# Transposes by DMA through memory instead of by TensorE, and no weight products on GpSimd, in a gated bidirectional encoder block

**Profiler page.** How to read it: one execution, slowest core, us unless ns; L and a number is a source line. 1 busy time by engine, 2 the same in 40 slices (tenths; PEclk the granted TensorE clock), 3 DMA queues, 4 the chain that set the end, 5 groups by cost and what they waited for, 6 DMA issues and landing times.

```text
span 1657.9 us, 29823 instructions; the slowest of 8 cores (1643.7 to 1657.9 us)
## 1 busy us (share of the span) xinstructions
PE 1490.8 (90%) x11492; PEld 1082.4 (65%) x11492; DVE 937.8 (57%) x1345; ACT 811.6 (49%) x1197; POOL 100.5 (6%) x97
## 2 busy tenths in 40 slices
PE   5759859998988889899957999999999999999997
PEld 0336527666656666677746777777777778777775
DVE  1235818888888888788842445444334543444443
ACT  1325516665655565666633454444545444455542
POOL 1000000121122222000000000000000000000000
PEclk9879979999999999999988999999999999999999
DMA  9993845863343443222693233222235332323311
GB/s 268 186 157 77 193 121 107 190 216 133 145 159 128 141 158 116 86 109 94 219 306 124 90 128 128 102 104 91 82 128 178 128 123 82 110 86 111 122 51 52
DMA packets 64429, 220.74 MB, mean 133 GB/s; under 512 B 10070, under 2 KB 10070, under 8 KB 58270
## 3 DMA queue, kind: packets, MB, share of 16 engines
q1 hardware_dynamic: 45856, 179.52, 30.5%
q0 software_dynamic: 18432, 39.30, 12.7%
HBM read 165.28 MB, written 81.27 MB: 149 GB/s over the span
## 4 chain that ended last, share of the span: by engine, by line
PE 69%; DVE 14%; DMA 7%; issue 4%; ACT 4%; another core or an unknown queue 1%; DVEq 0%; SPq 0%; ACTq 0%; POOL 0%; POOLq 0%
PE ps L660 27%; PE ps L653 13%; PE ps L530 12%; PE ps L523 9%; DMA W<-w_ada 3%; DMA W<-w_in 2%; DVE hT L1118 2%; DVE Cf L1080 1%; DVE tmm L1257 1%; DVE xn L1107 1%; DVE Cb L1080 1%; PE ps L552 1%; DVE T L1233 1%; DVE vsn L1188 1%
## 5 line engine op out<-in xcount | busy, mean ns | idle before, releaser
L530 PE MATMUL ps<-hT,W 128*128 128x256 bf16 x3072 | 363.8, 280 | 20.6 <-DMA W<-w_in 17.6
L530 PEld LDWEIGHTS ps<-hT,W 128*128 128x128 bf16 x3072 | 306.8, 100 | 71.2 <-issue 22.2
L523 PE MATMUL ps<-W,hT 128*128 128x512 bf16 x1024 | 239.6, 388 | 24.4 <-DVE T L1066 11.0
L660 PE MATMUL ps<-hT,W 128*128 128x256 bf16 x2048 | 231.4, 273 | 2.2 <-DVE wsT L1249 2.2
L660 PEld LDWEIGHTS ps<-hT,W 128*128 128x128 bf16 x2048 | 199.6, 98 | 28.7 <-issue 2.6
L523 PEld LDWEIGHTS ps<-W,hT 128*128 128x128 bf16 x1024 | 99.5, 100 | 144.6 <-issue 43.3
L1288 DVE SCALAR_TENSOR_TENSOR qk<-qk,ps 128x1024 f32<-128x1024 f32 x32 | 39.1, 1221 | 266.1 <-PE ps L660 266.1
L844 ACT ACTIVATE vb<-ps 128x1024 bf16<-128x1024 f32 x32 | 32.7, 1023 | 189.5 <-PE ps L523 189.4
L653 PE MATMUL ps<-W,vb 128*128 128x512 bf16 x512 | 117.0, 382 | 6.0 <-DVE T L1233 3.1
L653 PE MATMUL ps<-W,hT 128*128 128x512 bf16 x512 | 115.7, 379 | 3.1 <-DVE tmm L1257 3.1
L660 PE MATMUL ps<-Cf,W 128*128 128x256 bf16 x1024 | 117.0, 273 | 0.0
(11 more groups left out here) (164 smaller groups left out, 2291.5 us busy)
## 6 DMA issues: line engine op xcount, KB each, us to landing
xt<-x SPq DMA_DIRECT2D x48, 512.0 KB, 6.9
s_qk<-qk SPq DMA_DIRECT2D x16, 1024.0 KB, 4.3
gu<-s_qk SPq DMA_DIRECT2D x16, 1024.0 KB, 4.9
W<-s_wst SPq DMA_DIRECT2D x7, 2048.0 KB, 9.9
W<-w_in POOLq DMA_DIRECT2D x5, 2048.0 KB, 52.9
W<-w_ada SPq DMA_DIRECT2D x8, 1024.0 KB, 16.9
s_hts<-hT SPq DMA_DIRECT2D x16, 512.0 KB, 2.8
s_v<-vb SPq DMA_DIRECT2D x16, 512.0 KB, 2.6
```

The lines of the kernel that those rows point to most:

```text
L523: ins = e.matmul(P[pr][:, H[n]], lhsT=h[:, kc, k * 128:(k + 1) * 128], rhs=W[:, kc, H[n]], start=(kc == 0), stop=(kc == 7))
L530: ins = e.matmul(P[pr][:, m * ST:(m + 1) * ST], lhsT=W[:, kc, c0 + m * 128:c0 + (m + 1) * 128], rhs=h[:, kc, :], start=(kc == 0), stop=(kc ...
L660: ins = e.matmul(P[pr][:, m * ST:(m + 1) * ST], lhsT=W[:, kc, c0 + m * 128:c0 + (m + 1) * 128], rhs=h[:, kc, :], start=(kc == 0), stop=(kc ...
```

**Starting point.**

| | before |
|---|---|
| time, median of 3 (lowest to highest) | 1662.76 us (1659.22 to 1664.39) |
| the profiled execution: its time, and the span of the core shown | 1659.43 us, 1657.9 us |
| TensorE busy (matmuls) | 1490.8 us, 90% |
| VectorE busy | 937.8 us, 57% |
| ScalarE busy | 811.6 us, 49% |
| GpSimd busy | 100.5 us, 6% |
| DMA, mean | 133 GB/s |
| chain of work that ended last | PE 69%, DVE 14%, DMA 7%, issue 4%, ACT 4% |

**Reference program.**

```python
mod = silu(c) @ w_ada + b_ada;  shift, scale, gate = split(mod, 3)
h = rmsnorm(x, norm_g) * (1 + scale) + shift                   # D = 1024
q, k, v, z_gla, ra_f, ra_b, u, vs, z_gmlp, m_gla, m_gmlp = split(h @ w_in)
# two decays from ra_f, ra_b; chunks of 64; 4 heads, dk = 128, dv = 256
o = gla_chunked(q, k, v, log_a_f) + flip(gla_chunked(flip(q), flip(k), flip(v), flip(log_a_b), strict))
o = o * rsqrt(mean(o * o) + EPS) * gla_norm_g
y_gla = (o * silu(z_gla)) @ w_br_gla
sg = einsum(gmlp_ws, layernorm(gelu(vs))) + gmlp_bs            # within chunks of 128 tokens
y_gmlp = (gelu(u) * sg * silu(z_gmlp)) @ w_br_gmlp
merged = sigmoid(m_gla) * y_gla + sigmoid(m_gmlp) * y_gmlp
return rmsnorm(x + gate * (merged @ w_out), final_g)
```

**Patch.** All four transposes by TensorE go. Instead the tile is stored to memory and read back by a transposing DMA into SBUF: xn through s_xn into hT (which VectorE then scales in place), the backward keys through s_qk into ktok[0], the forward keys from s_qk into ktok[1], og through s_og into ogT. SP issues all of these, and waits in its queue for the store to land before it issues the transposing load. The copies of these tiles from PSUM go. GpSimd does no products any more: w_out is stored without the gate, and VectorE multiplies the output product by the gate in the residual; ScalarE multiplies w_br_gla by the norm weight, one 128x1024 block in each of 8 stages of phase 1. Some buffers move (q and k of phase 2 into the x buffer, x of phase 2 into G and gu), in phase 2 the second m_gmlp product comes ahead of both w_br_gla products, and the load of Wqk is split in two.

```diff
+            def xn_transpose(q):                                # SP
+                e.wait_ge(d_xn, q + 1)
+                e.dma_start(out=xns[q % 2].rearrange("(k p) n -> p k n", p=128), in_=xn[:]).then_inc(st_xn, 16)
+                if q >= 2:
+                    e.wait_ge(p_k, q - 1)
+                    e.wait_ge(st_hT[q % 2], 16 * (q // 2))
+                e.wait_ge(st_xn, 16 * (q + 1))
+                e.dma_start_transpose(out=hT[q % 2][:], in_=xns[q % 2]).then_inc(ld_ht, 16)
+
+            def kb_transpose(q):                                # SP
+                e.wait_ge(d_kb, q + 1)
+                e.dma_start(out=qks[st1(q)[1]][:, KB * D:], in_=qk[:, KB, :]).then_inc(st_kb, 16)
+                if q >= 1:
+                    e.wait_ge(p_kv, n_kv(q - 1))
+                else:
+                    e.wait_ge(m_msk, 17)
+                e.wait_ge(st_kb, 16 * (q + 1))
+                e.dma_start_transpose(out=ktok[0][:], in_=qks[st1(q)[1]][:, KB * D:]).then_inc(ld_kt, 16)
...
             for s in range(NST + 1):                             # SP, phase 1
                 q = s - 1
                 if q >= 0:
                     g = st1(q)[1]
+                    kb_transpose(q)
                     if q % PER:
                         sb_store(q, 0)
                     e.wait_ge(d_kf, q + 1)
-                    e.dma_start(out=qks[g], in_=flat(qk)).then_inc(st_qk, 16)
+                    e.dma_start(out=qks[g][:, 0:KB * D], in_=qk[:, 0:KB, :].rearrange("p k n -> p (k n)")
+                                ).then_inc(st_qk, 16)
+                if s + 1 < NST:
+                    xn_transpose(s + 1)
                 if s + 2 < NST:
-                    e.wait_ge(d_xn, s + 2)
                     x_load(s + 2)
...
+        def load_kt(e, s):                                      # SP, phase 2
+            if s >= 1:
+                e.wait_ge(r_kv, n_kv(s - 1))
+            e.dma_start_transpose(out=ktok[1][:], in_=qks[s][:, KF * D:(KF + 1) * D]).then_inc(ld_k2, 16)
...
                         load_sb(e, s + 1)
+                        load_kt(e, s + 1)
+                    for k in range(2):
+                        e.wait_ge(v_og, 2 * s + k + 1)
+                        e.dma_start(out=ogs[s % 2][k * 128:(k + 1) * 128, :], in_=og[k]).then_inc(st_og, 16)
+                    if s >= 1:
+                        e.wait_ge(r_bg, 2 * s)
+                    e.wait_ge(st_og, 32 * (s + 1))
+                    e.dma_start_transpose(out=ogT, in_=ogs[s % 2]).then_inc(ld_og, 16)
...
             def h_evac(q):                                       # DVE, phase 1
                 seq = st1(q)[0]
-                e.wait_ge(p_h, q + 1)
-                if q >= 2:
-                    e.wait_ge(p_k, q - 1)
-                    e.wait_ge(st_hT[q % 2], 16 * (q // 2))
+                e.wait_ge(ld_ht, 16 * (q + 1))
                 for kc in range(8):
-                    ins = e.tensor_scalar(out=hT[q % 2][:, kc, :], in0=PB[d][:, kc * ST:(kc + 1) * ST],
+                    ins = e.tensor_scalar(out=hT[q % 2][:, kc, :], in0=hT[q % 2][:, kc, :],
...
                 if q >= 0:                                       # PE, phase 1
-                    e.wait_ge(a_kt, q + 1)
+                    e.wait_ge(ld_kt, 16 * (q + 1))
+                    e.wait_ge(d_sp, 2 * q + 2)
                     e.wait_ge(a_v, 2 * q + 2)
                     pe_kv(e, q, 1)
...
                     e.wait_ge(a_u, 2 * s + 1)
-                    if s + 1 < NST:
-                        trans_h(s + 1)
                     e.wait_ge(a_u, 2 * s + 2)
                     fm(a, Wzm, h, 512).then_inc(p_zm, 1)
                 if q >= 0 and has_kv(q, 1):
                     e.wait_ge(a_v, 2 * s + 1)
                     pe_kv(e, q, 0)
                 if s < NST:
-                    if s + 1 < NST:
-                        e.wait_ge(d_h, s + 2)
                     e.wait_ge(d_vsn, 2 * s + 2)
...
-                    e.wait_ge(v_og, 2 * s + 2)                   # PE, phase 2
-                    for k in range(2):
-                        for kc in range(8):
-                            ins = e.transpose(out=PB[b][:, kc * ST + k * 128:kc * ST + (k + 1) * 128],
-                                              in_=og[k][:, kc * 128:(kc + 1) * 128], identity=ident[:])
-                    ins.then_inc(r_ot, 1)
                     e.wait_ge(b_zg, 2 * s + 2)
                     fm(c, Wu, h, 0).then_inc(r_mm, 1)
+                    e.wait_ge(v_og, 2 * s + 2)
+                    fm(b, Wu, h, 512).then_inc(r_mm, 1)
                     e.wait_ge(b_ml, 2 * s + 1)
-                    e.wait_ge(b_ot, s + 1)
+                    e.wait_ge(ld_og, 16 * (s + 1))
                     fm(a, Wzm, ogT, 0).then_inc(r_bg, 1)
                     e.wait_ge(b_ml, 2 * s + 2)
-                    fm(d, Wu, h, 512).then_inc(r_mm, 1)
-                    e.wait_ge(b_mm, 2 * s + 1)
-                    fm(c, Wzm, ogT, 512).then_inc(r_bg, 1)
+                    fm(d, Wzm, ogT, 512).then_inc(r_bg, 1)
...
             def residual(j, k):                                  # DVE, phase 2
                 r = (2 * j + k) % 4
                 e.wait_ge(r_wo, 2 * j + k + 1)
                 e.wait_ge(ld_x[r], 16 * (j // 2 + 1))
-                e.tensor_tensor(out=xt2[r][:], in0=P[(c, d)[k]][:, :], in1=xt2[r][:], op=ALU.add).then_inc(v_wo, 1)
+                e.wait_ge(ld_gB, 16 * (j // PER + 1))
+                e.wait_ge(v_mrg, 2 * j + k + 1)
+                e.tensor_tensor(out=tmm[k][:], in0=P[(c, d)[k]][:, :], in1=gateB, op=ALU.mult).then_inc(v_wo, 1)
+                e.wait_ge(v_wo, 2 * j + k + 1)
+                e.tensor_tensor(out=xt2[r], in0=tmm[k][:], in1=xt2[r], op=ALU.add).then_inc(v_xr, 1)
...
-                e.tensor_tensor(out=fout[k % 2], in0=fin[k % 2], in1=by, op=ALU.mult).then_inc(g_fold, 1)   # GpSimd
+                        e.activation(out=fout[kc % 2], in_=fin[kc % 2], func=AF.Identity, scale=gngT[:, kc:kc + 1]
+                                     ).then_inc(a_fold, 1)       # ACT, phase 1
```

More of the change, by code:

```diff
@@ L69, in build_program @@
     sbs = nc.dram_tensor("s_sb", [2 * NST, 128, D], BF16, kind="Internal").ap()
-    wst = nc.dram_tensor("s_wst", [7, 128, 8 * D], BF16, kind="Internal").ap()
+    xns = nc.dram_tensor("s_xn", [2, ST, D], BF16, kind="Internal").ap()
+    ogs = nc.dram_tensor("s_og", [2, ST, D], BF16, kind="Internal").ap()
+    wst = nc.dram_tensor("s_wst", [6, 128, 8 * D], BF16, kind="Internal").ap()
     gates = nc.dram_tensor("s_gate", [2, D], F32, kind="Internal").ap()
@@ L119, in build_program @@
         egb = sb(top, "egb", [128, NST, 16], F32)
-        xt = sb(top, "xt", [128, D], F32, 2)
+        xts = sb(top, "xt", [128, 2, D], F32)
+        xt = [xts[:, k, :] for k in range(2)]
         scT = sb(top, "scT", [128, 8, NSEQ], F32)
-        (ld_c, ld_a4, ld_id, ld_wra, ld_wvs, ld_wu, ld_wv, ld_wzm, ld_wqk, ld_sc, sc_rdy, wa_mm, m_row, m_t, m_tr, b_rs,
-         b_in, b_wsb, b_bb, m_alpha, m_msk) = sems("", "ld_c ld_a4 ld_id ld_wra ld_wvs ld_wu ld_wv ld_wzm ld_wqk ld_sc sc_rdy "
+        (ld_c, ld_a4, ld_id, ld_wra, ld_wvs, ld_wu, ld_wv, ld_wzm, ld_wqk, ld_wk, ld_sc, sc_rdy, wa_mm, m_row, m_t, m_tr, b_rs,
+         b_in, b_wsb, b_bb, m_alpha, m_msk) = sems("", "ld_c ld_a4 ld_id ld_wra ld_wvs ld_wu ld_wv ld_wzm ld_wqk ld_wk ld_sc sc_rdy "
                                                   "wa_mm m_row m_t m_tr b_rs b_in b_wsb b_bb m_alpha m_msk")
@@ L155, in build_program @@
         zero = sb(top, "zero", [128, 1], F32)
-        warm = sb(top, "warm", [128, NST], F32)
+        warm = sb(top, "warm", [128, NST], BF16)
         stage = flat(Wst).bitcast(F32).rearrange("p (k n) -> p k n", n=D)
-        grow, gateB = stage[0:2, 3, :], stage[:, 0, :]
+        grow = stage[0:2, 3, :]
         fin = [stage[:, 1, :], stage[:, 2, :]]
@@ L172, in build_program @@
         ws32 = T[:].rearrange("p (a b) -> p a b", a=8)
-        msk32 = flat(ktok).bitcast(F32)
+        msk32 = flat(ktok[0]).bitcast(F32)
         ones32 = Sb[0][:].bitcast(F32)[:, 0:128]
[L176 to L179, removed]
+        (p_ra, p_vs, p_zf, p_zb, p_kv, p_u, p_v, p_zm, p_sg, p_q, p_k, p_gt) = sems(
+            "p_", "ra vs zf zb kv u v zm sg q k gt")
+        (a_ss, a_vs, a_ex, a_ln, a_s, a_u, a_lr, a_E, a_eg, a_zm, a_v) = sems(
+            "a_", "ss vs ex ln s u lr E eg zm v")
         (d_ra, d_kb, d_kf, d_q, d_bn, d_xn, d_T, d_Ts, d_sc, d_vsn, d_h, d_sp, d_sg, d_gz, d_gt) = sems(
             "d_", "ra kb kf q bn xn T Ts sc vsn h sp sg gz gt")
-        g_init, g_fold = sems("g_", "init fold")
+        g_init, a_fold = sems("", "g_init a_fold")
+        st_kb, st_xn, ld_kt, ld_ht, st_og, ld_og, ld_k2 = sems("", "st_kb st_xn ld_kt ld_ht st_og ld_og ld_k2")
         st_qk, st_pr, st_gt, ld_bg, ld_gB, st_w = sems("", "st_qk st_pr st_gt ld_bg ld_gB st_w")
@@ L189, in build_program @@
         GATE_S = 2
```

(115 more changed lines are left out.)

122 lines of the change are left out of this document (32 added, 90 removed).

**Forecast.** The prediction took TensorE to bound the kernel, busy for 1490.8 of 1657.9 us. Its terms summed as 1663 - 54 - 20 + 4 = 1593 us, range 1560 to 1780.

**Effect.** Change in run time: +2.0%.

The changed kernel takes 1695.70 us (median of three executions, 1687.97 to 1704.44 us) against 1662.12 us (median of four): ratio 1.0205, 95% interval 1.014 to 1.027, so it is slower, by some 2%. In some executions one die shows a lower clock and takes longer; they (here a fourth, 1821.2 us) and the cores of such a die are left out of all times, ratios and stage lengths.

A forecast was written before the change was run, and what follows sets the result against it.

The forecast's parts named there:

- 54 us of products with the identity matrix: TensorE, both phases: every identity product goes, 26.05 us in phase 1 and 27.72 us in phase 2, together 53.8 us.
- 20 us of idle time: Phase 1 gate matmul: of 34.0 us waiting in 13 stages for a PSUM bank, 20 us counted as gained.
- 4 us added for round trips through memory that come late: Store and transposing load in each place: 4 us added for stages where the round trip misses its margin.
- landing times taken as medians of the whole span: New round trips: a 512 KB store lands in 2.6 us and a load in 4.8 us.
- the round trip just fits: Phase 2, ogT: round trip ends near 1236 us, TensorE needs it about 1237.9; phase 1 backward keys have similar margin.
- the extra multiply of the residual off the path: Residual on VectorE: the extra multiply lies off the path and releases PSUM no later than the add did.
- GpSimd's products off the path: Weight products on GpSimd: claimed to lie off the path; no term in the sum.
- The prediction's rival: Transposing DMA lands in 12 us instead of 5; 32 stages wait about 5 us each, near 1750 us; slower 0.43.
- The estimate of 2 us: Transposing DMA: at the skill's 261 GB/s, 512 KB would take an estimated 2 us and the sum would stay.

**Why the prediction was wrong.**

It forecast 1593 us: 1663 us less 54 us of products with the identity matrix and 20 us of idle time, with 4 us added for round trips through memory that come late. The kernel took 1696 us, 2% more than before.

**Main cause: the round trips collide with the weight copies.** In each of stages 1 to 5 of phase 1 GpSimd's queue copies 2 MB of phase 2 weights from memory to memory, and it starts each copy within a few us of the store of the normalized x. The store, 512 KB, lands in 2.8 to 3.5 us (medians of the eight cores) in later stages; with the copy beside it the landing takes 10 to 15 us (or, where the store gets ahead, the load behind it takes up to 19.6 us). VectorE waits for the load at the head of its queue (a median of 11.6 to 13.7 us), and the add to the recurrent state, which TensorE needs, stands behind it. The four of these stages without the gate loads take 52.6 us in the mean; with no products on GpSimd and the transposes left on TensorE they take 40.9. Over stages 1 to 5 that is 297 against 245 us. The spans differ by 51 us (1678 and 1627, means of the eight cores), about the same: elsewhere the steady stages of phase 2 are 17 us shorter, and the start, stages 6 to 11 and the hand-over are 7, 6 and 3 us longer. Three runs with plain loads of the same bytes, which leave the transposition out, show that it is the copies: with copies at the old place these stages take 50.6 us, with copies in halves between the round trips 41.9, and with the copies moved to stages 7 to 11 they take 40.8 while stages 7 to 11 rise from 41 to 50 us. Cutting them and moving them between the round trips was worth 44 us (1675.5 to 1631.6). With the transposing loads in place no run that moves the copies has a time; that the same collision costs them at least as much is inferred from the same stages, the same store landings and the same waits, and from stages 7 to 14 of the changed kernel, which have the transposing loads but no copy and take 41 to 42 us. Nor is there a run in which VectorE does the state add ahead of hT, which might have hidden part of the wait.

The Trainium skill, "DMA: Bandwidth & Descriptors" (Issuing engines are not separate DMA queues), says that DMAs of all issuing engines run on the same 16 DMA engines and interleave. The trace agrees: a store on SP's queue takes 10 to 15 us instead of about 3 beside a copy that GpSimd issued.

**The step that failed: landing times taken as medians of the whole span.** The prediction put a store at 2.6 us and a load at 4.8, the medians of two other transfers over the whole span, and judged that the round trip just fits. In the steady stages it did: in phase 2 TensorE took up the transposed output ogT 12.5 us after VectorE began gate_o, the product with the output gate, and did not wait for it. But the term of 4 us for late round trips was 52 us in five stages. Four such 2 MB copies were in the profile of the kernel before, in stages 1 to 4; they cost nothing there (stages 1 and 3 took 40.9 us, as stages 12 to 14 without a copy), since no small transfer stood on the chain.

**The 54 us of identity products.** They left TensorE, but gave little. In phase 1 a stage of 40.8 us with the products takes 41 to 42 without them, where no copy runs: TensorE now waits about 1.7 us for ScalarE's silu of the gate, where it used to transpose. In phase 2 the products gave 1.3 us a stage (49.5 to 48.2 us with the longer residual in both), and the residual took it back. Beside the copies TensorE also worked more slowly: the same 299 matmuls took 41.8 us at a mean granted clock of 0.91 in a stage with a copy, 38.8 us at 1.00 in one without.

**The prediction put the extra multiply of the residual off the path; that was wrong.** It argued that the multiply releases PSUM no later than the add did. But the add that now follows it stands ahead of gate_o in VectorE's queue, and TensorE waits 1.2 us a stage for gate_o. In the kernel with the longer residual, but with the transposes on TensorE, a stage of phase 2 goes from 48.2 to 49.5 us. With the second add of the changed kernel moved behind the first half of gate_o, the stage takes 46.9 us instead of 48.2 (the kernel 1.2% instead of 2.05% more than before, with overlapping intervals).

**It put GpSimd's products off the path; that was wrong too, the other way.** Without them, and with the longer residual, the kernel before takes 1637.4 us, ratio 0.982: stages 4 to 11 take 40.8 to 41.2 us instead of 44.4 to 48.6, some 48 us in all, and phase 2 takes 18 us more. The prediction read the 34 us that the gate matmul (of the spatial gating branch) waited for hT as a matter of the PSUM bank, and counted 20 us of them as gained by its release; but with the transposes, and so the bank, left as they were, the wait fell to 9.4 us. It was VectorE that came late. The kernel before, two stretches of one stage, start and duration in us:

```profile
598.22 2.85 POOL L453 TENSOR_TENSOR W<-W 128x1024 bf16<-128x1024 f32 x1 [28.36 <-PE ps L530]
...
599.09 2.01 DVE L1085 COPY totf<-Cf 128x16 f32<-128x16 f32 x1 [0.17 <-DVE Cf L1080]
...
602.77 2.36 POOL L453 TENSOR_TENSOR W<-W 128x1024 bf16<-128x1024 f32 x1
603.14 3.11 DVE L1053 TENSOR_SCALAR T<-T,egb 128x256 f32<-128x256 f32 x4
```

The changed kernel, the same two operations:

```profile
598.49 0.17 DVE L1071 COPY totf<-Cf 128x16 f32<-128x16 f32 x1 [0.17 <-DVE Cf L1066]
...
600.70 1.38 DVE L1039 TENSOR_SCALAR T<-T,egb 128x256 f32<-128x256 f32 x4
```

A copy of 16 columns lasts 2.01 us instead of 0.17: it ends when GpSimd's product ends (601.1 us). Over stages 4 to 11 VectorE is busy for 315.0 us with the products and 271.0 without them (core 1). What is longer are copies, tensor_scalar and tensor_tensor instructions among SBUF tiles; instructions that read PSUM keep their time. The Trainium skill, "SBUF — State Buffer" (Who interferes with whom), says that VectorE's copy and tensor_scalar can take a port pair that GpSimd shares, and that whoever comes second waits for the whole instruction. The trace agrees, with these numbers.

**The prediction's rival was right in its direction, not in its mechanism.** It had every one of 32 stages wait 5 us for a slow transposing DMA, 1750 us in all. In quiet stages such a load of 512 KB lands in 4.5 us (median of the eight cores, 4.1 to 6.5), a plain one in 3.9 (3.2 to 5.3); replacing all transposing loads by plain ones took the ratio from 1.0205 to 1.0086. The mode of the load thus costs about 1.2%, the smaller part.

Settled are the collision, the residual's add and GpSimd's products. Open is the start, where stage 1 comes 7 us later than with TensorE transposes. All DMA engines are busy there: the first transposing load of all lands 36 to 40 us after its issue (a plain one 12 to 14), and TensorE of the slowest core waits 34 us for it, but then only 3 us for the weights of phase 1, for which it waited 27 us before the change. No run takes this apart.

**What to carry to other kernels.**

Before a transposition or any short hand-over goes through memory, look at what else the DMA engines do at that very moment: take the landing time of a small transfer from the stage where a bulk copy runs, not the median over the span, and put bulk copies between the round trips. Work taken off the busiest engine counts only if no other engine's result is due just behind it; read the next wait before counting the gain. An engine with little to do can still hold up a busy one: compare the longest duration of a short instruction with its median, and see which engine runs beside the long ones.

**What the runs showed of the hardware that was not expected.**

- Beside a 2 MB copy from GpSimd's queue (17 to 26 us) a 512 KB store from SP's queue took 10 to 15 us (medians of a stage over the cores; 18.9 at most) instead of 2.8, and a transposing load up to 19.6 us instead of 4.5. Beside two 2 MB loads from SP's own queue a 256 KB store took 13.4 to 16.2 us instead of 2.4.
- A transposing load also holds SP's queue: in quiet stages 1.3 to 3.6 us for xn (median 1.9), 1.2 to 2.0 for the backward keys (1.2) and 1.3 to 3.5 for og (1.3), beside a copy up to 15.1 us, against 0.3 us for the plain loads in their place. What SP issues next waits behind it.
- The 512 KB transposing load of xn landed in 4.5 us in quiet stages of phase 1 (a plain one 3.9), that of og in 4.7 (3.3), the 256 KB one of the backward keys in 4.1 (3.4), medians of the eight cores. The estimate of 2 us by the rate that the Trainium skill, "DMA: Bandwidth & Descriptors" (Latency and other measured facts), gives does not show as a landing time; the landing decides here.
- A product on GpSimd lengthened VectorE's 16-column copy from 0.17 to 2.01 us.
- In a stage in which TensorE waited 12.8 us it was granted a mean clock of 0.91 instead of 1.00, and the same matmuls took 3 us longer.
